# The odd layer norm with v summed on VectorE beside its projection, and squares added up between the centrings

**Profiler page.** How to read it: one execution, slowest core, us unless ns; L and a number is a source line. 1 busy time by engine, 2 the same in 40 slices (tenths; PEclk the granted TensorE clock), 3 DMA queues, 4 the chain that set the end, 5 groups by cost and what they waited for, 6 DMA issues and landing times.

```text
span 3856.7 us, 43293 instructions
## 1 busy us (share of the span) xinstructions
PE 3463.8 (90%) x16228; PEld 2777.9 (72%) x16228; DVE 1803.7 (47%) x2368; ACT 908.5 (24%) x1689; POOL 1581.2 (41%) x2013
## 2 busy tenths in 40 slices
PE   7998899978978999979899898889868989999988
PEld 6777888867865667757677577777756767678867
DVE  5763323236794454653523546474543344222333
ACT  3232212122002342323112322222221122210021
POOL 3544832204692224533354254243313434334523
PEclk9999999979999999989999999899979999999999
DMA  3122321102222012121112110000002101111211
GB/s 112 50 71 66 104 66 55 55 6 77 53 84 76 20 31 66 39 93 41 46 47 88 69 44 28 23 28 28 28 12 79 55 23 48 46 54 37 82 36 66
DMA packets 300658, 205.30 MB, mean 53 GB/s; under 512 B 25749, under 2 KB 277657, under 8 KB 300473
## 3 DMA queue, kind: packets, MB, share of 16 engines
q1 hardware_dynamic: 271241, 132.77, 12.5%
q10 hardware_dynamic: 29232, 69.95, 5.0%
HBM read 173.06 MB, written 29.63 MB: 53 GB/s over the span
## 4 chain that ended last, share of the span: by engine, by line
PE 61%; DVE 15%; ACT 4%; POOL 4%; issue 2%; PEld 1%; ACTq 1%; DMA 1%; PEldq 1%; DVEq 0%; POOLq 0%; SPq 0%
PE ps L343 45%; PE ps L1417 4%; PE ps L889 3%; DVE wrk L753 3%; POOL w_lo L2676 2%; ACT wrk L917 2%; PE ps L902 1%; POOL w_hi L2671 1%; PE ps L1788 1%; DVE wrk L942 1%; PE ps L2159 1%; DVE small L945 1%; PE ps L779 1%; DVE wrk L732 1%; PEld ps L2185 1%
## 5 line engine op out<-in xcount | busy, mean ns | idle before, releaser
L2671 POOL TENSOR_TENSOR w_hi<-w_raw,pool_one 128x256 fp32r<-128x256 f32 x1004 | 688.9, 715 | 2223.1 <-PE ps L343 2190.8
L343 PE MATMUL ps<-h_hi,w_hi 128*128 128x512 f32 x2928 | 1207.1, 412 | 83.2 <-POOL w_lo L2676 23.8
L343 PE MATMUL ps<-h_lo,w_hi 128*128 128x512 f32 x2928 | 1154.3, 394 | 0.0
L343 PE MATMUL ps<-h_hi,w_lo 128*128 128x512 f32 x2928 | 1154.0, 394 | 0.0
L2676 POOL TENSOR_TENSOR w_lo<-w_raw,w_hi 128x256 fp32r<-128x256 f32 x1004 | 893.4, 918 | 23.2
L343 PEld LDWEIGHTS ps<-h_hi,w_hi 128*128 128x128 f32 x2928 | 558.4, 191 | 258.7 <-issue 100.8
L343 PEld LDWEIGHTS ps<-h_hi,w_lo 128*128 128x128 f32 x2928 | 557.5, 190 | 121.4
L343 PEld LDWEIGHTS ps<-h_lo,w_hi 128*128 128x128 f32 x2928 | 559.9, 191 | 113.7 <-issue 9.4
L343 PE MATMUL ps<-y_hi,w_hi 128*128 128x512 f32 x704 | 290.8, 413 | 30.9 <-issue 30.1
L343 PE MATMUL ps<-y_hi,w_lo 128*128 128x512 f32 x704 | 277.5, 394 | 0.0
L343 PE MATMUL ps<-y_lo,w_hi 128*128 128x512 f32 x704 | 277.3, 394 | 0.0
(11 more groups left out here) (358 smaller groups left out, 3798.6 us busy)
## 6 DMA issues: line engine op xcount, KB each, us to landing
w_raw<-in_w_in SPq DMA_DIRECT2D x87, 512.0 KB
w_raw<-in_even_w_in SPq DMA_DIRECT2D x48, 512.0 KB
away<-wrk ACTq DMA_DIRECT2D x80, 256.0 KB, 2.0
wrk<-away ACTq DMA_DIRECT2D x32, 512.0 KB
w_raw<-in_odd_w_in SPq DMA_DIRECT2D x32, 512.0 KB
wrk<-in_x ACTq DMA_DIRECT2D x16, 512.0 KB, 8.1
w_raw<-in_w_br SPq DMA_DIRECT2D x32, 256.0 KB
w_raw<-in_even_w_out SPq DMA_DIRECT2D x24, 256.0 KB
```

What stands on the lines that cost most here:

```text
L343: mm = nc.tensor.matmul(ps[:, b, 0:n], w[:, slot, k, :], rhs(part, k, b), start=(k == 0 and q == 0), stop=(k == nk - 1 and q == 2))
L2671: ins = nc.gpsimd.tensor_tensor(hi, raw, one[:, 0:2], ALU.mult)
```

**Old kernel.**

| | before |
|---|---|
| median of three timed runs | 3864.75 us (3854.51 to 3866.74) |
| profiled execution, span | 3856.7 us |
| TensorE busy | 3463.8 us (90%) |
| VectorE busy | 1803.7 us (47%) |
| ScalarE busy | 908.5 us (24%) |
| GpSimd busy | 1581.2 us (41%) |
| mean granted TensorE clock | 0.951 |

**Reference program.**

```python
def layernorm(x, g, b):
    xf = x.astype(jnp.float32)
    mu = jnp.mean(xf, axis=-1, keepdims=True)
    xc = xf - mu
    y = xc * lax.rsqrt(jnp.mean(xc * xc, axis=-1, keepdims=True) + EPS)
    return (y * g.astype(jnp.float32) + b.astype(jnp.float32)).astype(x.dtype)

def chunked_spatial_gating(u, v, ln_g, ln_b, w_s, b_s):
    b, s, _ = u.shape
    vn = layernorm(v, ln_g, ln_b)
    ...
    mixed = jnp.einsum('gts,bnsgc->bntgc', ws, vc) + b_s.T[None, None, :, :, None]
    return u * mixed.reshape(b, s, C_WIDTH)

def odd_layer(x, mem_n, g_norm, w_in, ln_g, ln_b, w_s, b_s, w_mem_kv, w_out):
    h = rmsnorm(x, g_norm)
    proj = h @ w_in
    ...
    u, v, q_m, z = jnp.split(proj, cuts, axis=-1)
    c_out = chunked_spatial_gating(u, v, ln_g, ln_b, w_s, b_s)
    m_out = memory_attention(q_m, mem_n, w_mem_kv)
    y = jnp.concatenate([c_out, m_out], axis=-1) * jax.nn.silu(z)
    return x + y @ w_out
```

**Patch.** The odd layer norm gets a function of its own. VectorE adds the eight tiles of v into tile 9 in a side thread of the section that projects v (14 adds, each after ScalarE's copy of its tile), and TensorE takes one ones-matmul a half over that sum. In the norm, the square of the first tile goes to tile 9, the others alternate between the halves-wide slots of tile 8; VectorE adds the squares of tiles 1 to 6 into tile 9 between its centrings, and TensorE takes two ones-matmuls a half: one over those added squares, one over the square of tile 7. The stage is planned at 44 units where it was 50, and the positions of its parts differ. The first layer norm of the kernel ("B norm") keeps the old function.

```diff
--- before.py
+++ after.py
@@ -757,7 +757,7 @@
         ch.after(max(last))
 
 
-    def layer_norm(name, tile, nk, width, g, tmp, finish=None, us=50.0, ready=None, rooted=None):
+    def layer_norm(name, tile, nk, width, g, tmp, finish=None, us=50.0):
 
         sq, rs = tmp
         total = sig.take("ln_total", 2)
@@ -772,8 +772,6 @@
 
         def f_pe(pe):
             for b in range(2):
-                if ready:
-                    ready(pe, b)
                 for k in range(nk):
                     yield at(0, 0.2, b, k)
                     mm = nc.tensor.matmul(ps[:, 4 + b, :], ones, tile(k, b), start=(k == 0), stop=(k == nk - 1))
@@ -799,8 +797,6 @@
                 act.wait_ge(summed.sem, summed.nth(b * nk + nk - 1))
                 nc.scalar.activation(wt(rs, b), ps[:, 2 + b, :], ACT.Sqrt, bias=EPS,
                                      scale=1.0 / width).then_inc(root.sem, 1)
-            if rooted:
-                rooted(act)
             if finish:
                 for b in range(2):
                     for k in range(nk):
@@ -826,6 +822,80 @@
                                                    ALU.mult).then_inc(scaled.sem, 1)
         stage(name, us, pe=f_pe, act=f_act, dve=f_dve)
         return finished
+
+
+    def summed_layer_norm(name, tile, nk, width, g, scratch, sums, shifted, v_summed, rooted, us):
+
+        total = sig.take("ln_total", 2)
+        centered = sig.take("ln_centered", 2 * nk)
+        squared = sig.take("ln_squared", 2 * nk)
+        added = sig.take("ln_added", 2 * (nk - 2))
+        summed = sig.take("ln_summed", 2)
+        root = sig.take("ln_root", 2)
+        scaled = sig.take("ln_scaled", 2 * nk)
+        add_of = lambda b, k: (added.sem, added.nth(b * (nk - 2) + k - 1))
+
+        at = lambda first, share, b, k: first + share * (b * nk + k) / (2 * nk)
+
+        def f_pe(pe):
+            for b in range(2):
+                pe.wait_ge(v_summed.sem, v_summed.nth(b))
+                nc.tensor.matmul(ps[:, 4 + b, :], ones, wt(sums, b), start=True, stop=True).then_inc(total.sem, 1)
+            for b in range(2):
+                yield at(0.05, 0.6, b + 1, 0) - 1e-5
+                pe.wait_ge(*add_of(b, nk - 2))
+                nc.tensor.matmul(ps[:, 2 + b, :], ones, wt(sums, b), start=True, stop=False)
+                pe.wait_ge(squared.sem, squared.nth(b * nk + nk - 1))
+                nc.tensor.matmul(ps[:, 2 + b, :], ones, wt(scratch, (nk - 1) % 2), start=False,
+                                 stop=True).then_inc(summed.sem, 1)
+
+        def f_act(act):
+            for b in range(2):
+                for k in range(nk):
+                    yield at(0.05, 0.6, b, k) + 1e-6
+                    act.wait_ge(centered.sem, centered.nth(b * nk + k))
+                    if k >= 3:
+                        act.wait_ge(*add_of(b, k - 2))
+                    if b and k == 1:
+                        act.wait_ge(summed.sem, summed.nth(0))
+                    nc.scalar.activation(wt(scratch, k % 2) if k else wt(sums, b), tile(k, b),
+                                         ACT.Square).then_inc(squared.sem, 1)
+                yield at(0.05, 0.6, b + 1, 0) - 1e-6
+                act.wait_ge(summed.sem, summed.nth(b))
+                nc.scalar.activation(wt(sums, b), ps[:, 2 + b, :], ACT.Sqrt, bias=EPS,
+                                     scale=1.0 / width).then_inc(root.sem, 1)
+            rooted(act)
+            for b in range(2):
+                for k in range(nk):
+                    yield at(0.7, 0.3, b, k + 1)
+                    act.wait_ge(scaled.sem, scaled.nth(b * nk + k))
+                    shifted(k, b)
+
+        def f_dve(dve):
+            ch = chains["dve"]
+
+            def add(b, k):
+                dve.wait_ge(squared.sem, squared.nth(b * nk + k))
+                if k >= 2:
+                    dve.wait_ge(*add_of(b, k - 1))
+                nc.vector.tensor_tensor(wt(sums, b), wt(sums, b), wt(scratch, k % 2), ALU.add).then_inc(added.sem, 1)
+            for b in range(2):
+                dve.wait_ge(total.sem, total.nth(b))
+                for k in range(nk):
+                    yield at(0.05, 0.6, b, k)
+                    nc.vector.scalar_tensor_tensor(tile(k, b), ps[:, 4 + b, :], -1.0 / width, tile(k, b),
+                                                   ALU.mult, ALU.add).then_inc(centered.sem, 1)
+                    if k >= 2:
+                        add(b, k - 1)
+            for b in range(2):
+                yield at(0.7, 0.29, b, 0)
+                dve.wait_ge(root.sem, root.nth(b))
+                ch.link(nc.vector.reciprocal(wt(sums, b), wt(sums, b)))
+                for k in range(nk):
+                    yield at(0.7, 0.29, b, k)
+                    nc.vector.scalar_tensor_tensor(tile(k, b), tile(k, b), g(k), wt(sums, b), ALU.mult,
+                                                   ALU.mult).then_inc(scaled.sem, 1)
+        stage(name, us, pe=f_pe, act=f_act, dve=f_dve)
 
 
     def softplus(name, a, e, z, z2, q):
@@ -2412,6 +2482,24 @@
     w3o = A["odd_w_out_2"][0].rearrange("(b k p) n -> b p k n", b=3, p=P)
     r_ov = run(4, *both(w3, C3_V))
     project("odd v", r_ov, to_tiles(0), ready=part_ready(h_parted))
+    v_summed = sig.take("v_summed", 2)
+
+    def v_sum(dve):
+        ch, last = chains["dve"], [0, 0]
+        for k in range(1, KD):
+            for b in range(2):
+                yield when(r_ov, k, b)
+                out_taken(dve, r_ov.t0 + k, b)
+                if k > 1:
+                    ch.after(last[b])
+                ins = nc.vector.tensor_tensor(wt(9, b), wt(9, b) if k > 1 else wt(0, b), wt(k, b), ALU.add)
+                if k < KD - 1:
+                    last[b] = ch.mark(ins)
+                else:
+                    ins.then_inc(v_summed.sem, 1)
+    on("side")
+    stage("odd norm there", 24.0)
+    stage("odd v summed", dense_us(r_ov) + 1.0, ("dve",), dve=v_sum)
     section()
     on("dense")
     at_oq = project_away("odd q", run(2, *both(w3, C3_Q)), None)
@@ -2423,9 +2511,9 @@
     def mix_weights(act):
         act.dma_start(w_s.rearrange("p (g s) -> p g s", g=8),
                       A["odd_w_s_2"][0].rearrange("g t s -> t g s")).then_inc(mix_weights_in, 16)
-    layer_norm("odd ln", lambda k, b: wt(k, b), KD, D, lambda k: col("odd_ln_g_2", k), (8, 9),
-               lambda k, b: nc.scalar.activation(wt(k, b), wt(k, b), ACT.Identity, bias=col("odd_ln_b_2", k)),
-               ready=lambda pe, b: out_taken(pe, r_ov.t0 + 7, b), rooted=mix_weights)
+    summed_layer_norm("odd ln", wt, KD, D, lambda k: col("odd_ln_g_2", k), 8, 9,
+                      lambda k, b: nc.scalar.activation(wt(k, b), wt(k, b), ACT.Identity, bias=col("odd_ln_b_2", k)),
+                      v_summed, mix_weights, 44.0)
 
 
     section()
```

**Effect.** Change in run time: -0.42%.

The changed kernel takes 3846.92 us (median of six runs, 3841.45 to 3850.90) where the kernel before takes 3863.32 us in the six runs made for the comparison: 16.4 us less, a ratio of 0.9958 with a 95% interval of 0.9944 to 0.9973, which is 10 to 22 us. In per cent that is 0.42, and 0.27 to 0.56: the change is faster clear of zero, but the interval does not settle whether it passes 0.3%. The profiled execution has a span of 3849.1 us.

The account below looks back on a forecast made before the run. TensorE's instruction stream was taken to bound the changed section: 44 + 5 + 4 + 5 = about 58.5 us against 73.7, 15 us saved, less 3 us for clock, leaving 12. Forecast 3853 us, range 3843 to 3865.

Parts of the forecast that it names:

- TensorE's instruction stream: First to last q matmul, 3324.42 to 3398.07 us: TensorE runs almost without a gap; 26 calls leaving it save 22.4 us.
- The price of a ones-matmul: On TensorE: ten profile instructions took 4.29 us, two make a call, so 0.86 us a call; 32 calls become 6.
- The adds beside v's projection: 14 new adds fall on an idle VectorE; only the last is near an end, covered by six matmuls (1.63 us).
- 2 us for each of the squares' sums: In the norm, TensorE reaches each half's squares' sum before VectorE's centrings and adds are done: about 2 us each.
- 5 us for the fourth q copy: ScalarE places 13 of 16 shifts ahead of this copy; TensorE wants its bank at about 37 us: 5 us more.
- the 13 scalings at 0.86 us each: Needed, with both reciprocals (3.35 us each), by shifts ahead of the fourth q copy; ends near 42 us into the section.
- The clock: A pause lowers TensorE's clock: 3 us taken off the saving for that after the longest wait.
- The row that the forecast rests on: Granted clock of 0.55 after the loosely filled stretch ending at 3128 us, read as mostly the 1.2 GHz level.
- terms of loss: In the q section: about 2 us at each squares' sum, 5 us for the fourth q copy, 3 us for clock.
- 44 + 5 us of matmuls: TensorE's matmuls in the section: 192 q matmuls at 0.23 us, 44 us in all, and 5 us for the ones-matmuls left.
- 44 + 5 + 4 + 5: Section's sum: q matmuls, remaining ones-matmuls, waits at the squares' sums, wait for the fourth q copy; given as about 58.5 us.

**Why the prediction was right, with two of its terms too large.**

**The main cause.** The prediction said that TensorE's instruction stream sets the time where the change acts, and it does. The change takes 26 calls of a matmul with the matrix of ones, 0.86 us each and 22.4 us in all, out of that stream. The stretch from the first q matmul to the start of the last q copy went from 73.7 to 59.5 us. With the same number of ones-matmuls put back into the changed kernel, read by nobody, it was 72.1 us and the kernel's time was level with before (ratio 1.0002, interval 0.9989 to 1.0015).

**The price of a ones-matmul.** The prediction read 0.86 us a call: 32 calls are 64 instructions in the trace, ten of which took 4.29 us. That held. With only the sum of v moved (14 calls gone) the stretch was 61.7 us, 12.1 us shorter, for a price of 12.0. In the same trace a q matmul of 512 columns takes 0.23 us, so a ones-matmul is 3.7 times as dear. The Trainium skill, "FP8 and Floating Point Precision", section "TensorE Precision Notes", says that true FP32 needs four passes through the array; this case's trace comes near it, with 3.7 against the q matmuls, whose operands are fp32r parts.

**The adds beside v's projection are free.** That was predicted from an idle VectorE and is shown: 78.54 us for the 345 matmuls with the adds, 78.56 without. The last add is covered by the first six q matmuls (1.63 us).

**The waits that come back.** The prediction gave 2 us for each of the squares' sums and 5 us for the fourth q copy (ScalarE's, which frees the bank that TensorE wants next), 9 us in all; the trace shows 1.4, 2.4 and 3.8, together 7.6 us. The places and causes were right. For the longest, TensorE wanted the bank 37.4 us into the stretch, as forecast (37). But the second half's adds ended at 22.7 us, where the forecast leaves room for 24 ahead of its reciprocals and scalings. It had the 13 scalings at 0.86 us each, 11.2 us in all, where they took about 10.6: the eight of the first half took 5.39 us, 0.67 each, and the eight of the second, beside GpSimd's splitting, 7.20 us, 0.90 each. And it left out the last shift and the copy itself, 1.3 us. TensorE went on at 41.2 us, where the forecast had 42. With the fourth q copy moved ahead of the second half's shifts on ScalarE that wait went, 0.7 us for the fifth copy were left, and the stretch was 54.8 us.

**The clock.** Predicted 3 us behind the longest wait, measured 1.7: the 72 matmuls behind it took 18.24 us for 16.5. The row that the forecast rests on, 0.55 from 3124 to 3128 us, is the clock within a loosely filled window and gives no length for the fall behind it. The granted clock was 0.82 and then 0.75 in the eight microseconds from 3370, and the matmuls came 0.43 us apart (the 1.2 GHz level) from 3372.62 to 3375.60, against 0.23 at the 2.4 GHz level. The Trainium skill, "TensorE: Matmul & The Clock Gate", section "Wait — 56ns, not 53.3ns?", gives 426.7 ns between starts for 512 columns at 1.2 GHz and 215.7 ns at 2.4 GHz; the trace agrees for the first and has 0.23 us for the second.

**The sum.** 73.7 - 22.4 + 7.6 + 1.7 = 60.6 us; the trace has 59.5. The difference is the 1.2 us for which TensorE had waited in the old norm and no longer waits; the prediction took none for that. It put the stretch at 58.5 + 3 = 61.5 us and the saving at 12 us; the stretch gained 14.2 and the kernel 16.4 (10 to 22). Its terms of loss were too large (12 us where 9.3 came). Two smaller slips go both ways: its 44 + 5 us of matmuls stand against 50.2 us in the trace (59.5 less the waits and the clock), and 44 + 5 + 4 + 5 is 58 and not 58.5. The stretch came out within 2.0 us in part by luck, as errors of either sign met.

The time of 3846.92 us lies 6 us under the 3853 us forecast, inside the range. Of these, 2.2 us are the stretch's (14.2 against 12) and 1.4 us the kernel before, whose median was 3863.32 us in six runs and 3864.75 in the three that the forecast started from. The other 2.2 us, between 14.2 and 16.4, lie within the timing's uncertainty: against the 31 runs of the kernel before that were timed later (median 3860.97 us) the difference would be 14.1 us. In the six profiled executions (before, after and four variants), whose code is the same up to v's projection, that projection's long run of 345 matmuls began anywhere from 3236.5 to 3251.4 us.

**What each half of the change is worth.** The sum of v alone: 12.1 us of the stretch. The squares alone, with TensorE summing v as before: 3.3 us of their 10.3, as they bring the waits; on top of the sum of v, 2.2 us (61.7 to 59.5), and 6.9 us with the fourth q copy moved ahead (61.7 to 54.8). Their part makes TensorE wait for a chain of VectorE and ScalarE that it used to run beside.

**What to carry to other kernels.**

Where one engine's stream sets the time, price what leaves it from the rows, and then walk the fixed order of every engine once more with the shortened stream: what was hidden under the removed work (here adds, reciprocals and scalings) comes out as waits, 7.6 of 22.4 us, and the clock may fall behind the longest. Work moved to an engine that is idle at that time gave all of its price back (12.1 of 12.0 us), work moved into a chain that the same stage then waits for gave a third (3.3 of 10.3). After such a change look at the copies that free a busy engine's banks: one that stood behind 13 shifts in ScalarE's order cost 3.8 us and 1.7 us of clock here, and one planned position took it away.

**What the runs showed of the hardware.**

GpSimd's splitting of a weight tile and VectorE's instructions with both inputs in SBUF slow each other. Timeline of VectorE and GpSimd in the changed kernel from 3346 us (start us, us, engine line op):

```profile
3346.61 3.30 POOL L2759 TENSOR_TENSOR w_hi<-w_raw,pool_one 128x256 fp32r<-128x256 f32 x4 [10.37 <-PE ps L343]
...
3347.80 1.07 DVE L881 TENSOR_TENSOR wrk<-wrk 128x512 f32<-128x512 f32 x1
...
3348.79 0.68 DVE L886 SCALAR_TENSOR_TENSOR wrk<-ps,wrk 128x512 f32<-128x512 f32 x1
...
3349.39 1.07 DVE L881 TENSOR_TENSOR wrk<-wrk 128x512 f32<-128x512 f32 x1
...
3349.99 4.14 POOL L2764 TENSOR_TENSOR w_lo<-w_raw,w_hi 128x256 fp32r<-128x256 f32 x4
...
3364.68 4.16 POOL L2764 TENSOR_TENSOR w_lo<-w_raw,w_hi 128x256 fp32r<-128x256 f32 x4
...
3364.84 7.20 DVE L896 SCALAR_TENSOR_TENSOR wrk<-wrk,cols 128x512 f32<-128x512 f32 x8
...
3381.28 2.81 POOL L2764 TENSOR_TENSOR w_lo<-w_raw,w_hi 128x256 fp32r<-128x256 f32 x4
```

Two adds take 1.07 us where the others take 0.68, and the four splitting instructions beside them take 3.30 us where the four at 3362.28, beside a reciprocal, take 2.33. The centrings, with one input in PSUM, stay at 0.68. The two slow adds explain 0.8 us of the second wait of 2.4. The Trainium skill, "SBUF — State Buffer", section "SBUF: two separate sides", says that VectorE instructions with two SBUF inputs and GpSimd's instructions take turns at a shared pair of ports and that the loser waits. The traces agree, with either engine as the loser: two further adds at 3350.99 and 3352.18 took 0.68 us, and there the second part of the splitting was long, 4.14 us where it takes 2.81 beside an idle VectorE at 3381.28.

The scalings show it more strongly, and they lie on the path to the longest wait. The second half's first four took 4.56 us (3364.84 to 3369.40), 1.14 each, beside the splitting that began at 3364.68. In the kernel with 26 ones-matmuls put back, where GpSimd splits nothing in that time, both halves take what the first takes here:

```profile
3352.73 5.39 DVE L905 SCALAR_TENSOR_TENSOR wrk<-wrk,cols 128x512 f32<-128x512 f32 x8
...
3361.42 5.39 DVE L905 SCALAR_TENSOR_TENSOR wrk<-wrk,cols 128x512 f32<-128x512 f32 x8
```

At 0.67 us each the four would have ended 1.9 us earlier, so by this estimate about half of the wait of 3.8 us was the collision's; no run moved the splitting away to show it. The adds beside v's projection cost GpSimd time too, 28 instructions for the high parts in each kernel (first before, then changed), and TensorE none:

```profile
L2671 POOL TENSOR_TENSOR w_hi<-w_raw,pool_one 128x256 fp32r<-128x256 f32 x28 | 16.3, 613 | 56.8 <-PE ps L343 56.8
L2759 POOL TENSOR_TENSOR w_hi<-w_raw,pool_one 128x256 fp32r<-128x256 f32 x28 | 19.1, 711 | 54.4 <-PE ps L343 54.4
```

A wait of TensorE of 2.4 us left the granted clock at 1.00 in the windows around it, and one of 3.8 us was followed by 0.82 and 0.75. The fall came 1.3 us after the matmuls had started again, so the price stands in the work behind the wait and not in the wait. These are single waits; no run here shows a limit between them.
